# Half of the output projection done inside the attention stage, with gate and residual stored, and the loads of that stage spread

## The chip, the cores and the metric

One Trainium2 chip, 8 cores, each of which runs the whole layer on one of the 8 batch elements with no exchange between them. The metric is the device time in microseconds of the slowest core. The kernel before takes 2550.7 us (median of 3 executions, 2550.2 to 2859.67).

## What is computed

`x` is [4096, 1024] per core. The reference, cut to what matters here:

```
h      = modulate(rms_norm(x), sh1, sc1)
q_a, k_a, v_a, qk_m, v_m, o_m, gates = split(h @ w_in)
y_attn = axial_gqa_attention(q_a, k_a, v_a)          # 8 heads of 64, 512 columns
y_mem  = bidirectional_mlstm(qk_m, v_m, o_m, gates)  # 4 heads of 128, 512 columns
mix    = concat(y_attn, y_mem) @ w_out               # [4096, 1024] @ [1024, 1024]
x      = x + g1 * mix                                # g1: a row of 1024, from c @ w_ada
h      = modulate(rms_norm(x), sh2, sc2)
ffn    = (silu(h @ w_gate) * (h @ w_up)) @ w_down    # hidden 2816
out    = rms_norm(x + g2 * ffn)
```

The product with `w_out` sums over 1024 rows: the first 512 belong to `y_attn`, the other 512 to `y_mem`.

## The kernel before, in words

Three stages follow one another on every engine. Stage 1 (0 to about 490 us of the span) normalises x and makes the input projection, stage 2 (about 490 to 1494 us) runs attention with the mLSTM beside it, and stage 5 (from there to the end) makes the output projection and the FFN in 8 blocks of 512 tokens (`tb`), each of 4 token tiles of 128 (`tt` from 0 to 31).

**Stage 2** is 512 steps T. In each, TensorE does two key tiles of 128 keys for one pair of heads and 512 queries: `scores(2T+3)`, `weigh(2T)`, `weigh(2T+1)`, `scores(2T+4)` (L909 and L928), and then at most one piece of other work, the filler. ScalarE does nothing but the exponentials (L1066), two a step. Scores go to two PSUM buffers of two banks each: `scores(g)` waits for the exponential of g-2, and the exponential of g waits for `scores(g)`. What the filler is, `fill_at(T)` says: from T = 4 on, steps go in threes ("both", "none", "third") and an item I of the mLSTM takes one such group, so T = 4 + 3I. In "both" run the second half of item I-1 and the first of item I; in "none" nothing; in "third" what the dictionary `third` holds for I: transposes of keys (kt_b, kt_f), of the finished mLSTM output (yt), of the finished attention output (turn_o, 4 transposes), or one of 8 pieces of the remaining adaLN product (ada_row, 8 matmuls of 512 columns at L118, and ada_col, 4 small fp32 matmuls that each show as 2 records at L124). Fillers use the PSUM banks ps[7] and ps[5] in turn (`FBs`), and their readers on VectorE follow in the same order.

`turn_o(o)` transposes the output of 2 heads for 512 tokens; VectorE copies it to `yst[o % 2]` (L1105) and SyncE stores it to the scratch tensor `mix_s` (L744), as it stores the mLSTM's output. Four of them (o = 4qb to 4qb+3) make one block of 512 tokens. SyncE's queue is an order written out by hand over T, but it waits for nothing that ties it to T: it runs ahead until a wait on a free buffer holds it. So the two loads of `load_bw` and the three of `load_out` (256 KB each) are issued together, once in 8 items. On GpSimd's queue go the weight loads for adaLN (`load_wa`), 44 casts of the FFN weights to bf16 scratch (`cast_ffn`, L840) at every eighth step, and from step 389 on the four loads of `wo`. The gate row g1 (and g2) is written to scratch (L795) at T = 300 and read back broadcast over the partitions (L798, L799) at T = 330.

In the last 16 steps `first_proj` does the output projection of tile 0, one matmul a step (L1026).

**Stage 5**: `load_mix` brings the 8 x 128 rows of a block of `mix_s` into `mb` (1 MB) and `out_proj(tt)` does 2 halves of 8 matmuls (L1376). For tiles 4 to 31 it stands between the down projections (L1397) of the block before. Per tile VectorE does `residual1`: two multiplications by g1 from PSUM (L1491), one addition of x (L1494), which `load_x5` brings from the input.

## Time and profile before

| | |
|---|---|
| median of 3 executions | 2550.7 us |
| the profiled execution | 2561.04 us, of which the span of its slowest core (5) is 2559.4 us |
| spans of the 8 cores in it | 2534.6 to 2559.4 us |
| granted TensorE clock, mean | 0.976 to 0.982 of full speed |
| busy on core 5 | PE 2286.6 us, ACT 1359.6, DVE 1052.4, POOL 446.8 |
| chain that ended last | PE 58%, ACT 29%, issue 7% |

All rows further down are of core 5 in that one execution. "Idle before" is the time for which an engine had nothing in it just before an instruction, and `<-` names what ended it; "issue" stands for time in which the profile shows nothing that the engine waited for.

### The profile page before, as it was taken

The numbers are of one execution on the slowest core, as the hardware profiler recorded it, in microseconds if no ns is written. First come the engines' busy times: TensorE is split into PE (matmuls) and PEld (weight loads), VectorE is DVE, ScalarE is ACT, GpSimd is POOL, SyncE is SP. The second block draws the span as 40 slices with busy tenths as digits, with TensorE's granted clock in tenths as the row PEclk, the third lists the DMA queues.
The fourth block names the chain that finished last, engine by engine and source line by source line (L and its number), as shares of the span: only waits on it lengthen the run. The fifth ranks groups of instructions, "written<-read, shape, count | busy, mean of one in ns | idle before, by whom it ended". The sixth has DMA issues, their size and how long they took to land.

```text
span 2559.4 us, 53353 instructions; the slowest of 8 cores (2534.6 to 2559.4 us)
## 1 busy us (share of the span) xinstructions
PE 2286.6 (89%) x19094; PEld 1186.5 (46%) x19094; DVE 1052.4 (41%) x1988; ACT 1359.6 (53%) x1739; POOL 446.8 (17%) x724
## 2 busy tenths in 40 slices
PE   3899999877788888887888789999999999999996
PEld 1444444444455555454555444444444444444442
DVE  1765665211245555555544332424242414251522
ACT  0345544699899899998999951212121212121210
POOL 1333332101133332232221200101010101010100
PEclk8999999999999999999999999999999999999998
DMA  9633331502454453453321164343535352525251
GB/s 168 150 80 83 95 97 42 124 18 51 65 98 85 78 89 76 58 81 83 76 51 39 41 153 147 107 148 112 152 108 156 104 160 100 164 96 168 90 141 41
DMA packets 135343, 254.32 MB, mean 99 GB/s; under 512 B 17520, under 2 KB 53616, under 8 KB 133872
## 3 DMA queue, kind: packets, MB, share of 16 engines
q1 hardware_dynamic: 116096, 196.24, 27.6%
q0 software_dynamic: 18992, 54.67, 12.1%
q8 instruction: 161, 2.64, 0.4%
q14 instruction: 94, 0.77, 0.1%
HBM read 242.55 MB, written 57.71 MB: 117 GB/s over the span
## 4 chain that ended last, share of the span: by engine, by line
PE 58%; ACT 29%; issue 7%; DVE 2%; DMA 2%; ACTq 1%; another core or an unknown queue 0%; POOL 0%; SPq 0%; DVEq 0%; POOLq 0%
ACT s_PT L1066 27%; PE psall L1424 12%; PE psall L1430 12%; PE psall L1397 12%; PE psall L367 5%; PE psall L1376 4%; PE psall L385 2%; PE psall L909 2%; PE psall L398 2%; PE psall L374 2%; PE psall L928 1%; DMA s_xt<-x 1%; PE psall L403 1%; PE psall L118 1%; ACTq L1065 1%
## 5 line engine op out<-in xcount | busy, mean ns | idle before, releaser
L1066 ACT ACTIVATE s_PT<-psall 128x1024 bf16<-128x1024 f32 x1024 | 947.0, 1092 | 54.2 <-PE psall L909 46.9
L909 PE MATMUL psall<-s_q_t,s_KT 64*128 64x512 bf16 x2048 | 408.2, 392 | 155.5 <-ACT s_PT L1066 143.7
L928 PE MATMUL psall<-s_Vaug,s_PT 128*128 128x65 bf16 x8192 | 348.7, 196 | 15.3 <-issue 14.2
L1476 ACT ACTIVATE s_sg<-psall 128x512 f32<-128x512 f32 x176 | 104.9, 596 | 469.8 <-PE psall L1424 469.8
L928 PEld LDWEIGHTS psall<-s_Vaug,s_PT 128*128 128x128 bf16 x8192 | 285.6, 99 | 132.0 <-issue 131.8
L1424 PE MATMUL psall<-s_KT,s_wgt 128*128 128x512 bf16 x1408 | 334.3, 380 | 2.6 <-ACT s_KT L1463 2.6
L1430 PE MATMUL psall<-s_KT,s_wut 128*128 128x512 bf16 x1408 | 333.9, 380 | 0.0
L1397 PE MATMUL psall<-s_wdT,s_hid 128*128 128x512 bf16 x1408 | 309.8, 379 | 0.9 <-DVE s_hid L1544 0.9
L1544 DVE TENSOR_TENSOR s_hid<-s_sg,psall 128x512 bf16<-128x512 f32 x176 | 120.9, 687 | 456.7 <-PE psall L1430 456.7
L909 PEld LDWEIGHTS psall<-s_q_t,s_KT 64*128 64x128 bf16 x2048 | 111.2, 93 | 292.8 <-issue 254.0
L1424 PEld LDWEIGHTS psall<-s_KT,s_wgt 128*128 128x128 bf16 x1408 | 138.0, 98 | 169.6 <-issue 4.5
L1430 PEld LDWEIGHTS psall<-s_KT,s_wut 128*128 128x128 bf16 x1408 | 138.1, 98 | 167.4 <-issue 2.2
L1397 PEld LDWEIGHTS psall<-s_wdT,s_hid 128*128 128x128 bf16 x1408 | 137.4, 98 | 165.7 <-issue 1.4
L852 POOL TENSOR_SCALAR s_Cf<-s_Pf,s_EG 128x129 bf16<-128x129 f32 x124 | 89.2, 719 | 527.3 <-DVE s_Pf L1133 473.4
L367 PE MATMUL psall<-s_hT,s_win 128*128 128x512 bf16 x768 | 171.9, 380 | 3.7 <-ACT s_so_st L505 3.7
L1150 DVE COPY s_Hraw<-psall 128x258 f32<-128x258 f32 x128 | 54.5, 426 | 191.8 <-PE psall L978 176.3
L1331 POOL TENSOR_SCALAR s_ss<-s_ss 128x1 f32<-128x1 f32 x32 | 6.2, 195 | 676.5 <-ACT s_junk L1456 676.5
L367 PEld LDWEIGHTS psall<-s_hT,s_win 128*128 128x128 bf16 x768 | 74.8, 98 | 93.4 <-issue 8.5
L1376 PE MATMUL psall<-s_wo,s_mb 128*128 128x512 bf16 x496 | 111.9, 379 | 1.6 <-DVE s_Osb L1090 1.6
L1456 ACT ACTIVATE s_junk<-s_x 128x1024 bf16<-128x1024 f32 x32 | 33.9, 1058 | 142.0 <-DVE s_x L1494 142.0
L1143 DVE SCALAR_TENSOR_TENSOR s_Pb<-s_Pb,s_EG,psall 128x129 f32<-128x129 f32 x120 | 41.6, 346 | 93.8 <-PE psall L955 93.8
L385 PE MATMUL psall<-s_raw,s_Dg 128*128 128x512 bf16 x320 | 74.7, 378 | 5.1 <-DVE s_v_st L553 3.9
(176 smaller groups left out, 2405.1 us busy)
## 6 DMA issues: line engine op xcount, KB each, us to landing
s_wgt<-wg_s SPq DMA_DIRECT2D x176, 256.0 KB, 3.0
s_wut<-wu_s SPq DMA_DIRECT2D x176, 256.0 KB, 2.9
s_xt<-x SPq DMA_DIRECT2D x62, 512.0 KB, 6.9
s_xt<-w_ada POOLq DMA_DIRECT2D x32, 256.0 KB, 6.5
s_QK<-qk_s SPq DMA_DIRECT2D x32, 256.0 KB, 7.0
s_mb<-mix_s SPq DMA_DIRECT2D x8, 1024.0 KB, 5.4
out<-s_Osb POOLq DMA_DIRECT2D x16, 512.0 KB, 3.0
out<-s_x2b POOLq DMA_DIRECT2D x16, 512.0 KB, 3.0
```

The source lines that it names most:

```text
L367: mm = pe.matmul(ps[4 + n % 2][:, :], win[:, k, FMC + f * 128:FMC + (f + 1) * 128], hT[tb % 2][:, k, :], start=(k == 0), stop=(k == 7))
L385: mm = pe.matmul(ps[6 + m % 2][:, :], Dg[:, f, k5, :], raw[b % 2][:, f, k5:k5 + 512], start=(k5 == 0), stop=(k5 == 4))
L852: pool.tensor_scalar(Cf[:, (i + 1) % 4, :], Pf[i % 2][:], EG[:, 0, i, j:j + 1], 0.0, op0=ALU.mult, op1=ALU.add).then_inc(pool_cf, 1)
L909: mm = pe.matmul(ps[2 * sl + e][:, :], KT[hp:hp + 64, kt * 128:(kt + 1) * 128], q_t[qb % 2][hp:hp + 64, pr, :], start=True, stop=True)
L928: mm = pe.matmul(ps[4 + 2 * e][:, qs * 65:(qs + 1) * 65], PT[g % 6][:, e * 512 + qs * 128:e * 512 + (qs + 1) * 128], Vaug[:, kt, e, :], st ...
L1066: act.activation(out=PT[g % 6][:], in_=psall[:, sl * 1024:(sl + 1) * 1024], func=AF.Exp, scale=0.125).then_inc(act_exp, 1)
L1376: mm = pe.matmul(ps[bank][:, :], mb[:, k, ti * 128:(ti + 1) * 128], wo[:, k, hf_ * 512:(hf_ + 1) * 512], start=(k == 0), stop=(k == 7))
L1397: mm = pe.matmul(ps[4 + hf_][:, :], hid[:, j, ti * 128:(ti + 1) * 128], wdT[:, j, hf_ * 512:(hf_ + 1) * 512], start=(j == 0), stop=(j == N ...
L1424: mm = pe.matmul(bg[:, :], wgt[n % 4][:, k * 128:(k + 1) * 128], h2T[:, k, :], start=(k == 0), stop=(k == 7))
L1430: mm = pe.matmul(bu[:, :], wut[n % 4][:, k * 128:(k + 1) * 128], h2T[:, k, :], start=(k == 0), stop=(k == 7))
L1476: act.activation(out=sg[n % 2][:], in_=ps[2 * (j % 2)][:, :], func=AF.Silu).then_inc(act_sg, 1)
L1544: dve.tensor_tensor(out=hid[:, j, :], in0=sg[n % 2][:], in1=ps[2 * (j % 2) + 1][:, :], op=ALU.mult).then_inc(dve_hid, 1)
```

## The change

- `half_proj`: for tiles 0 to 27 (7 of 8 blocks) the 4 matmuls over the attention half of `w_out` are done inside stage 2, straight from `yst`, 56 pieces (tile, half of the columns) of 4 matmuls of 512 columns. Each is the filler of a "none" step, at the items that `half_at` gives: at every second item for blocks 1 to 5, at every item for blocks 0 and 6; the first at T = 122, the last at T = 482. 30 of them have a "third" piece in the step behind them, which then also waits for `dve_half`.
- VectorE multiplies each by g1 into `pg` (128 x 512), GpSimd adds it to a tile of x in `xm` (two buffers, the later `x2b` and `fngb`), SyncE loads those tiles of x and stores the sums to the scratch tensor `xa_s`: 28 loads and 28 stores of 512 KB.
- Stage 5 reads `xa_s` in place of x for these tiles, loads only the mLSTM half of `mb`, and does 4 matmuls in place of 8 in each half of `out_proj`; `first_proj` shrinks from 16 to 8 steps. Block 7 is as before.
- `yst` has 8 buffers; the attention output of blocks 0 to 6 is no longer stored to `mix_s` (28 stores of 128 KB less).
- `load_bw` and `load_out` are cut into their single transfers, one in each of five items following one another, and each waits for `pe_S >= 2T`, so that SyncE keeps to T. The casts are halved (88, every fourth step). `wo` is loaded at T = 5 to 29. The g1 row is written at T = 107 and broadcast at T = 109, g2 stays, `fngb` is loaded at T = 497, behind the last store of `xa_s`.

The added and removed lines (indentation cut by 16, unchanged lines left out):

```
+NH = 7
+    xa_s = nc.dram_tensor("xa_s", [NH * 512, D], F32).ap()
-yst = [sb(p2, "yst%d" % i, [128, 512], BF16) for i in range(2)]
+yst = [sb(p2, "yst%d" % i, [128, 512], BF16) for i in range(4, 8)]
+yst = [sbA("yst%d" % i, [128, 512], BF16) for i in range(4)] + yst
+xm = [x2b, fngb]
+pg = [sb(pA, "pg%d" % i, [128, 512], F32) for i in range(2)]
-yst_out, y4_out, wcast = sems("yst_out", 2), sems("y4_out", 2), sem("wcast")
+yst_out, y4_out, wcast = sem("yst_out"), sems("y4_out", 2), sem("wcast")
+xm_in, xa_out, pe_half, dve_half, pool_half = sems("xm_in", 2), sems("xa_out", 2), sem("pe_half"), sem("dve_half"), sem("pool_half")
-FP = 495
+FP = 503
-store_at = {}
+turn_at = {}
-    while fill_at(T)[0] != "third" or fill_at(T)[1] in third or (T >= FP and fill_at(T)[1] % 2):
+    while fill_at(T)[0] != "third" or fill_at(T)[1] in third or (T >= FP - 8 and fill_at(T)[1] % 2):
-    store_at[T + 2] = o
+    turn_at[o] = T
+half_at, I = {}, 38
+for n in range(8 * NH):
+    qb = n // 8
+    I += 2 if n % 8 and 0 < qb < NH - 1 else 1
+    while T0 + 3 * I + 1 <= turn_at[4 * qb + 3]:
+        I += 1
+    half_at[I] = n
+half_T = {n: T0 + 3 * I + 1 for I, n in half_at.items()}
+    elif I in half_at:
+        pe.wait_ge(dve_half, half_at[I] + 1)
-    sp.dma_start(out=mix_s[pr * 128:(pr + 1) * 128, qb * 512:(qb + 1) * 512], in_=yst[o % 2][:]).then_inc(yst_out[o % 2], 16)
+    sp.dma_start(out=mix_s[pr * 128:(pr + 1) * 128, qb * 512:(qb + 1) * 512], in_=yst[o % 8][:]).then_inc(yst_out, 16)
+def load_xm(tt):
+    if tt >= 2:
+        sp.wait_ge(xa_out[tt % 2], 16 * (tt // 2))
+    sp.dma_start(out=xm[tt % 2][:], in_=x_d[tt * 128:(tt + 1) * 128, :]).then_inc(xm_in[tt % 2], 16)
+def store_xa(tt):
+    sp.wait_ge(pool_half, 2 * tt + 2)
+    sp.dma_start(out=xa_s[tt * 128:(tt + 1) * 128, :], in_=xm[tt % 2][:]).then_inc(xa_out[tt % 2], 16)
-    def load_bw(G):
+    def load_kb(G):
+    def load_vb(G):
+        j, q, s = G // 4, 3 - G % 4, G % 3
-    def load_out(og):
+    def load_qk(og, part):
-        if og >= 3:
+        if og >= 3 and part == 0:
-        sp.dma_start(out=QK[s][:, 0], in_=qk_s[j][:, q * 1024:(q + 1) * 1024]).then_inc(out_in[s], 16)
-        sp.dma_start(out=QK[s][:, 1], in_=qk_s[4 + j][:, q * 1024:(q + 1) * 1024]).then_inc(out_in[s], 16)
+        sp.dma_start(out=QK[s][:, part], in_=qk_s[4 * part + j][:, q * 1024:(q + 1) * 1024]).then_inc(out_in[s], 16)
+    def load_vo(og):
+        j, q, s = og // 4, og % 4, og % 3
-        if T in store_at:
-            store_y(store_at[T])
+        for o in range(4 * NH, 31):
+            if T == turn_at[o] + 2:
+                store_y(o)
+        if T == 80:
+            for tt in range(2):
+                load_xm(tt)
+        for tt in range(4 * NH):
+            if T == half_T[2 * tt + 1] + 2:
+                store_xa(tt)
+                if 1 <= tt and tt + 1 < 4 * NH:
+                    load_xm(tt + 1)
-        if T == 300:
-            sp.wait_ge(ada_mod, 12)
-            for i in range(2):
-                sp.dma_start(out=gv_s[i].rearrange("(k p) -> p k", p=128), in_=modT[:, 16 + 24 * i:24 + 24 * i], allow_slow_non_contiguous=True).then_inc(gv_out, 16)
+        if T in (107, 300):
+            i = T // 300
+            sp.wait_ge(ada_mod, 6 + 6 * i)
+            sp.dma_start(out=gv_s[i].rearrange("(k p) -> p k", p=128), in_=modT[:, 16 + 24 * i:24 + 24 * i], allow_slow_non_contiguous=True).then_inc(gv_out, 16)
+        if T == 109:
+            sp.wait_ge(gv_out, 16)
+            sp.dma_start(out=g1b[:], in_=gv_s[0:1, :].broadcast_to([128, 1024])).then_inc(g1_in, 16)
-            sp.dma_start(out=g1b[:], in_=gv_s[0:1, :].broadcast_to([128, 1024])).then_inc(g1_in, 16)
-            sp.dma_start(out=fngb[:], in_=fng_d).then_inc(fng_in, 16)
-                sp.dma_start(out=xt5[:, i * 1024:(i + 1) * 1024], in_=x_d[i * 128:(i + 1) * 128, :]).then_inc(x5_in[i], 16)
+                sp.wait_ge(xa_out[i], 16)
+                sp.dma_start(out=xt5[:, i * 1024:(i + 1) * 1024], in_=xa_s[i * 128:(i + 1) * 128, :]).then_inc(x5_in[i], 16)
+            sp.wait_ge(y4_out[0], 16 * 7)
+            sp.dma_start(out=mb[:, 4:8, :], in_=mixv[:, 4:8, 0:512]).then_inc(mb_in, 16)
+        if T == 497:
-                sp.wait_ge(yst_out[i], 16 * 2)
-            sp.wait_ge(y4_out[0], 16 * 7)
-            sp.dma_start(out=mb[:], in_=mixv[:, :, 0:512]).then_inc(mb_in, 16)
-        if T == 497:
-            sp.wait_ge(wcast, 16 * 44)
+                sp.wait_ge(xa_out[i], 16 * 2 * NH)
+            sp.dma_start(out=fngb[:], in_=fng_d).then_inc(fng_in, 16)
+            sp.wait_ge(wcast, 16 * 88)
-        if kind == "both" and I % 8 == 4:
-            G = (I + 12) // 8
-            if G < 16:
-                load_bw(G)
-            if 4 <= G < 20:
-                load_out(G - 4)
+        if kind == "both":
+            G, part = (I + 4) // 8 + 1, (I + 4) % 8
+            if part < 5:
+                sp.wait_ge(pe_S, 2 * T)
+            if G < 16 and part == 0:
+                load_kb(G)
+            if 2 <= G < 16 and part == 1:
+                load_vb(G)
+            if 4 <= G < 20 and part in (2, 3):
+                load_qk(G - 4, part - 2)
+            if 4 <= G < 20 and part == 4:
+                load_vo(G - 4)
-    def cast_ffn(i):
-        rs, src, dst = slice(i // 2 * 128, i // 2 * 128 + 128), (wg_d, wu_d)[i % 2], (wg_s, wu_s)[i % 2]
+    def cast_ffn(i, half):
+        r0 = i // 2 * 128 + 64 * half
+        rs, src, dst = slice(r0, r0 + 64), (wg_d, wu_d)[i % 2], (wg_s, wu_s)[i % 2]
-            pool.wait_ge(wcast, 16 * 44)
+            pool.wait_ge(wcast, 16 * 88)
-        if T % 8 == 5 and 4 <= T // 8 < 48:
-            cast_ffn(T // 8 - 4)
-        if T % 8 == 5 and 48 <= T // 8 < 52:
-            load_wo(T // 8 - 48)
+        if T % 4 == 1 and 8 <= T // 4 < 96:
+            cast_ffn(T // 8 - 4, T // 4 % 2)
+        if T % 8 == 5 and T // 8 < 4:
+            load_wo(T // 8)
+        if kind == "none" and I in half_at:
+            n = half_at[I]
+            tt, hs = n // 2, slice(n % 2 * 512, n % 2 * 512 + 512)
+            pool.wait_ge(dve_half, n + 1)
+            pool.wait_ge(xm_in[tt % 2], 16 * (tt // 2 + 1))
+            pool.tensor_tensor(out=xm[tt % 2][:, hs], in0=xm[tt % 2][:, hs], in1=pg[n % 2][:], op=ALU.add).then_inc(pool_half, 1)
-    pool.wait_ge(wcast, 16 * 44)
+    pool.wait_ge(wcast, 16 * 88)
-        if I - 1 in third:
+        if I - 1 in third or I - 1 in half_at:
-        if I <= NI:
+        if I in half_at:
+            pe.wait_ge(dve_half, half_at[I] + 1)
+        elif I <= NI:
+    def half_proj(I):
+        n = half_at[I]
+        tt, hf_ = n // 2, n % 2
+        qb, ti = tt // 4, tt % 4
+        wait_second_read(I - 1)
+        if n == 0:
+            pe.wait_ge(wo_in, 64)
+        pe.wait_ge(dve_yst, 4 * qb + 4)
+        for k in range(4):
+            mm = pe.matmul(FBs[(I - 1) % 2][:, :], yst[(4 * qb + k) % 8][:, ti * 128:(ti + 1) * 128], wo[:, k, hf_ * 512:(hf_ + 1) * 512],
+                           start=(k == 0), stop=(k == 3))
+        mm.then_inc(pe_half, 1)
-        hf_, k = m // 8, m % 8
+        hf_, k = m // 4, 4 + m % 4
-            pe.wait_ge(wo_in, 64)
-        if m == 8:
+        if m == 4:
-        mm = pe.matmul(ps[7 - 2 * hf_][:, :], mb[:, k, 0:128], wo[:, k, hf_ * 512:(hf_ + 1) * 512], start=(k == 0), stop=(k == 7))
+        mm = pe.matmul(ps[7 - 2 * hf_][:, :], mb[:, k, 0:128], wo[:, k, hf_ * 512:(hf_ + 1) * 512], start=(k == 4), stop=(k == 7))
+            elif kind == "none" and I in half_at:
+                half_proj(I)
-        if FP <= T < FP + 16:
+        if FP <= T < FP + 8:
-    if o >= 2:
-        dve.wait_ge(yst_out[o % 2], 16 * (o // 2))
-    dve.tensor_copy(yst[o % 2][:], bank[:, 0:512]).then_inc(dve_yst, 1)
+    if o >= 8:
+        dve.wait_ge(pe_half, 8 * (o // 4 - 1))
+    dve.tensor_copy(yst[o % 8][:], bank[:, 0:512]).then_inc(dve_yst, 1)
+            elif kind == "none" and I in half_at:
+                n = half_at[I]
+                if n == 0:
+                    dve.wait_ge(g1_in, 16)
+                dve.wait_ge(pe_half, n + 1)
+                if n >= 2:
+                    dve.wait_ge(pool_half, n - 1)
+                dve.tensor_tensor(out=pg[n % 2][:], in0=FBs[(I - 1) % 2][:, :], in1=g1b[:, n % 2 * 512:n % 2 * 512 + 512], op=ALU.mult).then_inc(dve_half, 1)
+    eng.wait_ge(pe_half, 8 * NH)
+    eng.wait_ge(pool_half, 8 * NH)
-    sp.dma_start(out=x_at(tt), in_=x_d[tt * 128:(tt + 1) * 128, :]).then_inc(x5_in[x_slot(tt)], 16)
+    if tt < 4 * NH:
+        sp.wait_ge(xa_out[tt % 2], 16 * (tt // 2 + 1))
+    sp.dma_start(out=x_at(tt), in_=(xa_s if tt < 4 * NH else x_d)[tt * 128:(tt + 1) * 128, :]).then_inc(x5_in[x_slot(tt)], 16)
-        if tb == 1:
-            for i in range(2):
-                sp.wait_ge(yst_out[i], 16 * 16)
-        sp.dma_start(out=mb[:], in_=mixv[:, :, tb * 512:(tb + 1) * 512]).then_inc(mb_in, 16)
+        k0 = 4 if tb < NH else 0
+        if tb == NH:
+            sp.wait_ge(yst_out, 16 * (32 - 4 * NH))
+        sp.dma_start(out=mb[:, k0:8, :], in_=mixv[:, k0:8, tb * 512:(tb + 1) * 512]).then_inc(mb_in, 16)
-            for k in range(8):
+            k0 = 4 if tb < NH else 0
+            for k in range(k0, 8):
-                               start=(k == 0), stop=(k == 7))
+                               start=(k == k0), stop=(k == 7))
```

## Rows read from the trace of the kernel before

**Rows 1.** The page's first line.

```profile
span 2559.4 us, 53353 instructions; the slowest of 8 cores (2534.6 to 2559.4 us)
```

**Rows 2.** Busy time by stretch: us, then each engine, clock, DMA share, GB/s.

```profile
757.00:955.00 198.00, 168.54 (x2393) 102.50 (x2391) 104.70 (x253) 183.39 (x199) 68.17 (x106) 0.97 0.50 87
1185.00:1375.00 190.00, 158.96 (x2376) 96.72 (x2377) 95.59 (x231) 189.56 (x207) 50.52 (x68) 1.00 0.25 59
1465.00:1505.00 40.00, 35.26 (x385) 18.47 (x386) 12.29 (x19) 30.41 (x36) 5.34 (x11) 1.00 1.03 210
1525.00:2540.00 1015.00, 1013.43 (x4861) 465.94 (x4859) 342.00 (x441) 190.42 (x320) 60.68 (x148) 1.00 0.41 126
```

**Rows 3.** The chain of waits in stage 5: start us, us, what.

```profile
1606.31 3.45 PE psall L1376 x16
```

**Rows 4.** Timeline, a "none" and a "both" step: start us, us, engine, instruction [idle before].

```profile
901.09 0.39 PE L909 MATMUL psall<-s_q_t,s_KT 64*128 64x512 bf16 x2
...
902.00 0.39 PE L909 MATMUL psall<-s_q_t,s_KT 64*128 64x512 bf16 x2 [0.52 <-ACT s_PT L1066]
...
902.92 0.39 PE L909 MATMUL psall<-s_q_t,s_KT 64*128 64x512 bf16 x2
...
903.25 0.23 PE L973 MATMUL psall<-s_Vo,s_Sm 128*128 128x129 bf16 x1
...
903.84 0.39 PE L909 MATMUL psall<-s_q_t,s_KT 64*128 64x512 bf16 x2
```

**Rows 5.** Timeline, an ada_row and an ada_col filler with what follows.

```profile
641.10 1.89 PE L118 MATMUL psall<-s_xt,s_cond 128*1 128x512 bf16 x8
...
642.92 0.39 PE L909 MATMUL psall<-s_q_t,s_KT 64*128 64x512 bf16 x2
...
643.46 5.61 ACT L1066 ACTIVATE s_PT<-psall 128x1024 bf16<-128x1024 f32 x6 [1.00 <-PE psall L909]
...
647.71 1.05 PE L124 MATMUL psall<-s_ones_f,s_mrow 1*128 1x1 f32 x8
...
648.69 0.39 PE L909 MATMUL psall<-s_q_t,s_KT 64*128 64x512 bf16 x2
...
649.23 1.02 ACT L1066 ACTIVATE s_PT<-psall 128x1024 bf16<-128x1024 f32 x1 [0.16 <-PE psall L909]
```

**Rows 6.** Lines of VectorE and GpSimd: busy us, mean ns | idle before.

```profile
L1491 DVE TENSOR_TENSOR s_x<-psall,s_g1b 128x512 f32<-128x512 f32 x64 | 44.1, 690 | 53.9 <-PE psall L1376 38.9 <-PE psall L1026 15.0
L883 POOL TENSOR_TENSOR s_hb<-s_hf 128x1024 f32<-128x1024 f32 x16 | 30.2, 1885 | 17.0 <-DVE s_hf L1210 17.0
```

**Rows 7.** Timeline around one stall of TensorE.

```profile
676.47 0.73 PE L928 MATMUL psall<-s_Vaug,s_PT 128*128 128x65 bf16 x10 [5.22 <-issue]
...
677.90 1.94 ACT L1066 ACTIVATE s_PT<-psall 128x1024 bf16<-128x1024 f32 x2 [5.64 <-PE psall L909]
```

**Rows 8.** Timeline of SyncE's queue: a burst of loads, and the g1/g2 write.

```profile
654.95 2.01 SPq L756 DMA_DIRECT2D s_Kb<-qk_s  x1
...
1073.64 12.25 SPq L795 DMA_DIRECT2D gv_s<-s_modT  x2
```

**Rows 9.** Waits in stage 2, 495 to 1500 us: us in total, times, longest.

```profile
ACT s_PT L1066 <- PE psall L909: 46.9, 47, 6.2
```

**Rows 10.** DMA in stage 2: traffic, then issues by line, us to landing.

```profile
DMA packets 34074, 71.19 MB, mean 71 GB/s; under 512 B 6054, under 2 KB 10922, under 8 KB 33219
...
s_xt<-x SPq DMA_DIRECT2D x2, 512.0 KB, 5.0
...
s_g1b<-gv_s SPq DMA_DIRECT2D x1, 512.0 KB, 15.4
```

**Rows 11.** Timeline at the passage to stage 5, VectorE behind `out_proj(1)`.

```profile
1496.30 0.69 DVE L1491 TENSOR_TENSOR s_x<-psall,s_g1b 128x512 f32<-128x512 f32 x1 [0.63 <-PE psall L1376]
...
1498.03 0.69 DVE L1491 TENSOR_TENSOR s_x<-psall,s_g1b 128x512 f32<-128x512 f32 x1 [1.03 <-PE psall L1376]
```

More of the change, by code:

```diff
@@ L783, in sp_stage2 @@
                     sp.wait_ge(pool_kv, 2 * NT)
-                    load_bw(0)
+                    load_kb(0)
+                    load_vb(0)
                     load_q(1)
-                    load_bw(1)
+                    load_kb(1)
+                    load_vb(1)
                     for T in range(NS):
-                        if T in store_at:
-                            store_y(store_at[T])
+                        for o in range(4 * NH, 31):
[9 more added lines that the diff above has]
+                                    load_xm(tt + 1)
                         if T % 64 == 2 and 2 <= T // 64 + 1 < NB:
                             load_q(T // 64 + 1)
-                        if T == 300:
-                            sp.wait_ge(ada_mod, 12)
-                            for i in range(2):
-                                sp.dma_start(out=gv_s[i].rearrange("(k p) -> p k", p=128), in_=modT[:, 16 + 24 * i:24 + 24 * i], allow_slow_non_contiguous=True).then_inc(gv_out, 16)
+                        if T in (107, 300):
[5 more added lines that the diff above has]
+                            sp.dma_start(out=g1b[:], in_=gv_s[0:1, :].broadcast_to([128, 1024])).then_inc(g1_in, 16)
                         if T == 330:
                             sp.wait_ge(gv_out, 32)
-                            sp.dma_start(out=g1b[:], in_=gv_s[0:1, :].broadcast_to([128, 1024])).then_inc(g1_in, 16)
                             sp.dma_start(out=g2b[:], in_=gv_s[1:2, :].broadcast_to([128, 1024])).then_inc(fng_in, 16)
-                            sp.dma_start(out=fngb[:], in_=fng_d).then_inc(fng_in, 16)
                         if T == 350:
```

## The prediction

> **What bounds the kernel now.** I read the page first, then the busy times by stretch, then the timeline of single steps, then the waits and the DMA view. Two stages matter, and they have different limits. From 1525 us to the end TensorE is busy 1013.43 of 1015.00 us and no other engine half as long: every matmul that leaves this stretch shortens the run by its full duration [rows 2]. In the attention stage the limit is ScalarE where nothing disturbs it: 189.56 of 190.00 us busy from 1185 to 1375, TensorE 158.96 [rows 2]. But TensorE is tied to it step by step. In the timeline two steps run from 902.00 to 903.84, so 1.84 us a step for two exponentials. In the "none" step TensorE starts its last scores at 901.09 and the next ones at 902.00, after 0.52 us of idleness that ScalarE ends. In the "both" step it is at 902.92, the filler starts 0.33 later at 903.25, and the next scores come at 903.84: the filler has 0.59 us, and the seven small matmuls there fill it exactly [rows 4]. So what a "none" step offers is 0.59 us, and no step further on gives back what is late, since ScalarE has no spare time to catch up in.
>
> What an overlong filler does is in the trace too. ada_row takes 1.82 us from its first matmul to the next scores (641.10 to 642.92), 1.23 us too long, and ScalarE idles 1.00 us. ada_col takes 0.98 us (647.71 to 648.69), 0.39 too long, and ScalarE idles 0.16 [rows 5]. Back to back its exponentials overlap in this view (six take 5.61 us where one takes 1.02), so its idle time understates the delay: it is nearer to the 0.39 than to the 0.16.
>
> The third thing is stalls. In the attention stage ScalarE waited 46.9 us for scores, 47 times, the longest 6.2 us [rows 9]. At most 8 x 1.00 + 8 x 0.16 = 9.3 us of it are the ada fillers. The rest comes mostly from few long holes, like the one at 671 us: TensorE idles 5.22 us with nothing that it waits for ("issue"), ScalarE 5.64 us [rows 7], 16 us after SyncE issued the first of five loads in a row [rows 8]. The granted clock says what comes after: mean 0.97 from 757 to 955 us against 1.00 in the undisturbed stretch, with ScalarE busy 183.39 of 198.00 us against all of the time [rows 2]; at 1.2 GHz TensorE can't keep up with ScalarE.
>
> **The change, part by part.** Durations are of the profiled execution, 2561.04 us, whose span is 2559.4 [rows 1]. It stands 10.3 us above the median of 2550.7, which is the time that I forecast against.
>
> *Taken from stage 5.* Tiles 4 to 27 are 24 tiles with 8 matmuls fewer each. Sixteen take 3.45 us, so 0.2156 each [rows 3], together 24 x 8 x 0.2156 = **-41.4 us**. Nothing late takes its place: VectorE is busy 342.00 of 1015.00 us there [rows 2], its work per tile stays as it is, and between two out_proj stands a down projection of at least 22 matmuls, 4.7 us, in which its two multiplications of 0.69 us [rows 6] are done. DMA in this stretch sheds 7 times half a megabyte and has a share of 0.41 [rows 2].
>
> *The passage between the stages.* Tiles 1 to 3 lose 24 matmuls, 5.2 us of TensorE. VectorE waited for out_proj(1) 0.63 and 1.03 us [rows 11]; behind that its own chain sets the pace. I take -1.7, bounds 0 and -5.2. The eight matmuls that first_proj loses stood singly in gaps that they didn't fill: 0. `fngb`, 512 KB more in the crowded 40 us ahead (DMA share 1.03, 210 GB/s [rows 2]), takes 512 / 210 = 2.5 us of transfer time; the x tiles behind it are used only after out_proj(2), so 0, at most +2.5.
>
> *half_proj.* 4 x 0.2156 = 0.86 us, and 0.09 from the last matmul to the scores, as behind ada_row (1.82 - 8 x 0.2156 = 0.10). That is 0.95 in a place for 0.59: 0.36 us late, 56 times, **+20.2 us**. From below: at ScalarE's idle time of the nearest filler, 0.16 for 0.98 us, 56 x 0.16 = 9. From above: no slack at all, 56 x 0.86 = 48.3. I take 0.36, since ada_col, only 0.03 us longer, gives 0.39 by TensorE's clock and 0.16 by ScalarE's.
>
> *VectorE.* 56 multiplications of 0.69 us [rows 6], 38.6 us over the 360 steps from T = 122 to 482 (some 660 us), in which it is busy about half the time [rows 2]. Its own time costs nothing. What is queued behind the new wait for `pe_half`: the read of the next "third" piece, then the copies of the next item. 30 pieces have a "third" filler in the next step, which waits for `dve_half`. It begins 1.24 us (0.91 + 0.33) after half_proj ends, VectorE needs 0.69, so the cover is half a microsecond. Where an output copy or the six operations of `finish` part 0 stand before it, it is gone: about six places at up to 1 us. I take +2, bounds 0 and 6. *GpSimd* adds 512 columns in about half of 1.885 us [rows 6] and is busy 68.17 of 198 us; the halved casts double their issues to 88. Its state products (L852, L858) stand behind the new waits for `xm_in`; they have more than two steps, 3.7 us. In blocks 0 and 6 x is asked for some 2.5 steps, 4.6 us, before its use and lands after 5.0 us [rows 10], covered by that slack: 0, at most +1 for each of 6 such tiles.
>
> *The g1 row.* Its write occupies SyncE's queue for half of 12.25 us [rows 8], the broadcast lands after 15.4 us [rows 10]. From T = 105, when g1 is there, to VectorE's first use at T = 123 are 18 steps, 33 us, against 21.5: 0. If that cover goes, VectorE, then TensorE, stand for the rest once, at most 10 us.
>
> *The queues.* Traffic in stage 2 rises from 71.19 MB [rows 10] by 56 x 0.52 - 28 x 0.13 = 25.7 MB. In the new order a store and a load of 512 KB go out one after the other once in 2 items (11 us), where before five loads of 256 KB went once in 8 items (44 us). 1.05 MB in 11 us is 95 GB/s on top of the 87 that the stretch from 757 to 955 carries with a share of 0.50 [rows 2]. Against this stand two things. The 1.3 MB bursts are taken apart, the casts halved, and the three broadcasts no longer go together. And from 1465 to 1505 us, at a share of 1.03, TensorE still was busy 35.26 of 40.00 us [rows 2]: a full DMA alone does not make the holes. The pot is 46.9 - 9.3 = 38 us. I take a fifth of it back, **-8 us**, between -38 (all gone) and +35 (as much again).
>
> The holes are TensorE standing with nothing to wait for, and if that is the fetch of its instructions, late behind data, then taking bursts apart helps and new data hurts. The Trainium skill, "Runtime: NRT & Kernel Launch", section Instruction fetch mechanics, says that an engine fetches its next block of instructions by DMA while it executes the current one, which is mostly hidden. By that rule the term is 0 instead of -8; the 5.22 us of the row speak against "hidden" if they are a fetch, which this view can't tell.
>
> **Sum.** 2561.0 - 41.4 - 1.7 + 20.2 + 2 - 8 = 2532.1 for this execution, less 10.3 for the median: 2521.8, forecast **2522 us**, 1.1% faster.
>
> **The rivals.**
> - *A: the holes go.* Spreading is the real gain. For it: the one burst shown comes 16 us ahead of its hole. Against it: the new traffic. 2522 + 8 - 38 = 2492.
> - *F: the holes stay as they are.* They come from something that the loads don't touch, or gain and loss cancel: 2522 + 8 = 2530. For it: the full DMA from 1465 to 1505 did not stop TensorE. Against it: the holes come by several microseconds, which no engine's work explains. The rule of the skill named above leads here.
> - *B: the added traffic makes holes of its own.* For it: a pair of transfers every 11 us, in the stretch that already has the lowest clock. Half as much again as the pot: 2522 + 8 + 19 = 2549.
> - *C: no slack in the "none" steps.* The scores that wait for ScalarE need the PSUM bank at once, and each piece costs its 0.86: 2522 + 28 = 2550. Against it: the 0.52 us idle and both ada fillers.
> - *D, the other side: a hole at every second added pair.* Place: TensorE's issue in steps 122 to 482. Price 5.64 us of ScalarE [rows 7], 14 times = 79: 2522 + 8 + 79 = 2609. It decides from about 13 of the 28 pairs on, where 2530 passes 2601. Against it: all 47 waits of the stage together came to 46.9 us before [rows 9].
> - *E: a late load stands in the chain* (g1 row, x tiles of blocks 0 and 6), 10 us and 6 x 1 us from the parts above, the change then not running as laid out: 2522 + 16 = 2538.
>
> **How the numbers follow.** Forecast 0.34 (its own range 2511, with the 9 us bound of half_proj, to 2530), F 0.20, A 0.16, B 0.13, C 0.07, E 0.06, D 0.04. The range 2497 to 2554 takes in F, B, C and E and leaves out most of A and all of D, under 2 in 10. Over 2% (51 us, about what can be told from no change) faster lies below 2499.7: most of A, 0.13. Over 2% slower lies above 2601.7: 0.04. Within: 0.83.
>
> **What would show it.** Right: L1376 with 280 matmuls at 0.216; a step with half_proj 0.3 to 0.4 us longer than the one before it; ScalarE's waits for L909 up by about 20 us in steps of a few tenths; fewer holes over 1.5 us. Wrong: a step with half_proj no longer than others, or 0.8 us longer; TensorE idle at "third" behind half_proj by more than 0.5 us on average; more or longer "issue" holes and a mean clock below 0.97 between T = 122 and 482; a hole in FFN blocks at out_proj.

## The result, and the profile after

The changed kernel takes 2529.45 us (median of 5 executions, 2527.79 at the least); the kernel before, run beside it, 2556.53, 2550.2 at the least. Its time is 0.990 of the time before (95% interval 0.9876 to 0.9924): 1% faster, less than the 2% that count as a difference here. Forecast were 2522 us within 2497 to 2554. Some executions of both kernels ran disturbed, at a lower clock, and the ratios here leave them out. The page of after begins, beside [rows 1]:

```profile
span 2526.3 us, 54028 instructions; the slowest of 8 cores (2508.4 to 2526.3 us)
```

Busy time by stretch of after (us of each engine, then granted clock, DMA share, GB/s), beside [rows 2]; the first one was not shown of before:

```profile
690.00:760.00 70.00, 53.24 (x690) 31.46 (x687) 29.38 (x76) 53.13 (x57) 19.67 (x35) 0.93 0.70 78
1185.00:1375.00 190.00, 167.90 (x2389) 98.56 (x2387) 107.42 (x245) 187.26 (x203) 65.49 (x82) 1.00 0.30 85
1525.00:2520.00 995.00, 981.17 (x4700) 450.12 (x4698) 345.59 (x444) 194.09 (x325) 83.29 (x152) 1.00 0.41 127
```

From 690 to 760 us ScalarE, which sets the pace here, works 53.13 of 70 us, at a clock of 0.93. The same stretch of before:

```profile
690.00:760.00 70.00, 60.60 (x847) 36.74 (x846) 30.12 (x84) 65.53 (x72) 19.16 (x37) 0.98 0.44 80
```

Twelve microseconds more were lost there, while the first half_proj runs at 737.5 us only; two stops of ScalarE, here called holes, at 698 and 715 us make 11 of them. Further on, from 1185 to 1375, ScalarE was nearly always busy before [rows 2] and idles 2.7 us now: there the half_proj steps are. The groups of instructions of after, the new out_proj, half_proj, its multiplication and its addition (busy us, mean ns of one | idle before, by whom):

```profile
L1462 PE MATMUL psall<-s_wo,s_mb 128*128 128x512 bf16 x280 | 65.3, 379 | 1.6 <-DVE s_Osb L1163 1.6
L1086 PE MATMUL psall<-s_wo,s_yst 128*128 128x512 bf16 x224 | 57.9, 381 | 1.0 <-DVE s_Hraw L1223 1.0
L1317 DVE TENSOR_TENSOR s_pg<-psall,s_g1b 128x512 f32<-128x512 f32 x56 | 38.6, 690 | 24.2 <-PE psall L1086 24.1
L932 POOL TENSOR_TENSOR s_x2b<-s_x2b,s_pg 128x512 f32<-128x512 f32 x28 | 36.0, 1286 | 28.8 <-DVE s_pg L1317 17.7 <-DMA s_x2b<-x 11.0
```

ScalarE's waits for scores on the slowest core, 485 to 1505 us (us in total, times, longest), beside [rows 9], and the traffic, beside [rows 10]:

```profile
ACT s_PT L1139 <- PE psall L966: 52.8, 89, 8.4
```

```profile
DMA packets 38552, 94.78 MB, mean 94 GB/s; under 512 B 7152, under 2 KB 7920, under 8 KB 36988
```

By stages (slowest core of each execution): from the first FFN matmul to the end 1045.1 us before, 1003.2 after (-41.9). Of this, 3.9 us lie at the very end, behind the last store to `out`: its issue stands 13.6 us before the end of the program before, 9.7 after, the same on nearly every core. From the last exponential to that matmul 22.2, then 20.1 (-2.1). From the first exponential to the last 1002.3, then 1012.1 (+9.8). Measured as what 1024 exponentials take beyond 1024 x 0.914 us, the attention stage loses 52.8 us on the mean core before (43 to 66) and 68.2 after (62 to 76). This "excess" is used below, since it sees all eight cores; it holds the holes, but the late steps behind long fillers too.

One half_proj step of after, in the timeline. Between the last two scores stand 1.30 us, where a step without work has 0.91, so the next scores come 0.97 us after half_proj began, as forecast:

```profile
1277.47 0.39 PE L966 MATMUL psall<-s_q_t,s_KT 64*128 64x512 bf16 x2
...
1278.39 0.39 PE L966 MATMUL psall<-s_q_t,s_KT 64*128 64x512 bf16 x2
...
1278.72 1.04 PE L1086 MATMUL psall<-s_wo,s_yst 128*128 128x512 bf16 x4
1279.69 0.39 PE L966 MATMUL psall<-s_q_t,s_KT 64*128 64x512 bf16 x2
```

Over all 56 such steps the exponentials start 0.37 us later than the step before (median; 0.00 in the same steps of before), 19.2 to 19.9 us a core. And this is the hole that nobody had forecast, on core 2 of after, behind the broadcast of the g1 row:

```profile
702.15 0.33 SPq L839 DMA_DIRECT2D s_g1b<-gv_s  x1
...
703.55 7.25 SPq L785 DMA_DIRECT2D s_Vb<-vm_s  x1
...
721.47 0.93 PE L985 MATMUL psall<-s_Vaug,s_PT 128*128 128x65 bf16 x14 [14.26 <-issue]
...
723.10 1.02 ACT L1139 ACTIVATE s_PT<-psall 128x1024 bf16<-128x1024 f32 x1 [14.76 <-PE psall L966]
```

What SyncE had waited for, on core 2, 660 to 740 us (us, times, longest):

```profile
SPq L838 <- DMA gv_s<-s_modT: 11.3, 1, 11.3
```

SyncE stands 11.3 us until the written row has landed, the next v load then holds its queue for 7.25 us, and TensorE and ScalarE stop for 14 us, TensorE with nothing that it waits for ("issue"). Such holes, 7 to 15 us in all, begin at 696 to 718 us on every core. On core 2 the hole comes behind the broadcast and the load; on core 3 one of 8.45 us begins 7 us before the write has landed, with no other issue of SyncE since:

```profile
693.58 0.38 SPq L836 DMA_DIRECT2D gv_s<-s_modT  x1
722.73 0.33 SPq L839 DMA_DIRECT2D s_g1b<-gv_s  x1
```

```profile
724.08 1.02 ACT L1139 ACTIVATE s_PT<-psall 128x1024 bf16<-128x1024 f32 x1 [8.45 <-PE psall L966]
```

The holes of before at about 850, 910 and 1150 us are gone. One at 834 to 840 us, 2.1 to 5.2 us long, is new on five cores. In all, ScalarE's idle times of over 1.5 us in this stage come to 21.8 us on the mean core before and 19.9 after, 6.2 of them a core both times: moved, not fewer.

### The profile page after: what moved, and what is told of

It is laid out like the page before. It is cut to its first block, busy times and chain, and to the rows that moved or that the text cites. A ratio compares the mean times of both kernels' runs of the same rounds, so it can differ in the third digit from the quotient of the medians.

```text
span 2526.3 us, 54028 instructions; the slowest of 8 cores (2508.4 to 2526.3 us)
## 1 busy us (share of the span) xinstructions
PE 2280.9 (90%) x19094; PEld 1173.7 (46%) x19094; DVE 1095.7 (43%) x2044; ACT 1365.5 (54%) x1739; POOL 560.8 (22%) x824
## 4 chain that ended last, share of the span: by engine, by line
PE 63%; ACT 22%; issue 7%; DVE 4%; DMA 3%; POOL 1%; ACTq 1%; DVEq 0%; SPq 0%; another core or an unknown queue 0%; POOLq 0%
ACT s_PT L1139 20%; PE psall L1510 12%; PE psall L1516 12%; PE psall L1483 10%; PE psall L369 5%; PE psall L966 5%; PE psall L985 4%; PE psall L387 2%; PE psall L1086 2%; PE psall L400 2%; PE psall L376 2%; DMA out<-s_x2b 2%; PE psall L1462 2%; DMA s_xt<-x 1%; PE psall L405 1%
## 5 line engine op out<-in xcount | busy, mean ns | idle before, releaser
L1139 ACT ACTIVATE s_PT<-psall 128x1024 bf16<-128x1024 f32 x1024 | 952.6, 1066 | 58.4 <-PE psall L966 52.8
L1416 POOL TENSOR_SCALAR s_ss<-s_ss 128x1 f32<-128x1 f32 x32 | 14.7, 461 | 628.3 <-ACT s_junk L1542 628.1
L1422 POOL TENSOR_SCALAR s_ss<-s_ss 128x1 f32<-128x1 f32 x32 | 18.3, 573 | 307.9 <-ACT s_junk L1542 307.9
L909 POOL TENSOR_SCALAR s_Cb<-s_Pb,s_EG 128x129 bf16<-128x129 f32 x124 | 47.4, 382 | 166.6 <-DVE s_Pb L1216 141.6
L1542 ACT ACTIVATE s_junk<-s_x2b 128x1024 bf16<-128x1024 f32 x16 | 16.9, 1057 | 119.6 <-DVE s_x2b L1608 119.6
```

The lines of the kernel that those rows point to most:

```text
L1139: act.activation(out=PT[g % 6][:], in_=psall[:, sl * 1024:(sl + 1) * 1024], func=AF.Exp, scale=0.125).then_inc(act_exp, 1)
L1542: act.activation(out=junk[:], in_=src, func=AF.Square, accum_out=(ss if kind == 5 else ss3)[:, tt:tt + 1]).then_inc(act_sq5, 1)
```

## The experiments

Three questions: what does the spread of the loads bring, where do the new holes come from, and does half_proj cost what its length says? The kernel before, run beside them, took at the least 2548.38, 2545.35, 2542.11 and 2544.75 us in the four groups, and after was measured in a fifth, beside a kernel before of 2550.2 us at the least; so times of different groups compare to some 5 to 8 us. Ratios are to the kernel before of the same group, with their 95% interval.

**The spread, undone and alone.** e1_bursts is after with the five loads in one burst again:

```diff
-    if part < 5:
-        sp.wait_ge(pe_S, 2 * T)
-    if G < 16 and part == 0:
-        load_kb(G)
-    if 2 <= G < 16 and part == 1:
-        load_vb(G)
...
+    if part == 0:
+        if G < 16:
+            load_kb(G)
+            load_vb(G)
+        if 4 <= G < 20:
+            load_qk(G - 4, 0)
...
```

> The changed kernel, with one part undone: the five loads of the mLSTM (256 KB each) go out together once in 8 items, as before the change, and SyncE isn't held to T. Theory S (taking the bursts apart is worth something): the ratio to the kernel before goes up from 0.990 to 0.994 to 1.00, and long holes at TensorE come back near 850 and 910 us. Theory N (the spread of the loads is worth nothing): ratio 0.990 within 0.002, and holes of the same number and length as in the changed kernel.

Measured: 2540.22 us, 11 above after, and excess 81.5 us against 68.2. Holes of 5 to 8 us are back at 814 to 823 us on seven cores, and of 4.2 to 7.1 us near 870 on four: theory S. e2_spreadonly is before with the spread loads and halved casts and nothing else of the change, and e11_wholecasts the same with whole casts:

> The kernel before, with only the loads of the mLSTM spread over five items and the FFN casts halved; no half_proj, g1 and g2 as before. Theory S: ratio 0.993 to 0.998, the holes at 850 and 910 us shorter or gone, that at 1070 to 1100 us unchanged (it comes from the g1/g2 write). Theory N: ratio 1.000 within 0.002.

> e2 with the casts of the FFN weights whole again (44 of 128 rows in place of 88 of 64), the loads of the mLSTM spread. Theory L (the bursts of loads make the holes): equal to e2 within 3 us, 2530 us. Theory C (the casts' 16 KB packets do): half or more of e2's gain goes, 2540 to 2550 us.

Measured: 2530.34 us for e2, against 2548.38 of the kernel before beside it, so -18, and 2535.79 for e11, 0.9938 [0.9914, 0.9962]. ScalarE's waits (their rows of e2 and of e11), against 46.9 us, 47 times, before [rows 9]:

```profile
ACT s_PT L1080 <- PE psall L923: 19.3, 28, 2.4
```

```profile
ACT s_PT L1079 <- PE psall L922: 19.8, 27, 2.5
```

The excess is 33.9 us on the mean core in e2 and 34.3 in e11, against 52.8: the spread of the loads alone takes 19 us of the excess, the casts nothing in this measure. Of the 5 us between the two medians the traces show 3.6 at the end of the program: behind the last store of `out` pass 13.6 us with whole casts (before and e11) and 10.0 with halved ones (e2), on every core. So the halved casts shorten the run where no prediction looked; why, is open. In e2 the holes left in the middle of the stage, 1.6 to 4.4 us, lie at 1054 to 1073 us, where the g1/g2 rows are written.

**The g1 row and the traffic.** e4_nog1row leaves out the early write of the g1 row, and takes as `g1b` plain rows of an input:

```diff
-    if T in (107, 300):
+    if T == 300:
...
-    sp.wait_ge(gv_out, 16)
-    sp.dma_start(out=g1b[:], in_=gv_s[0:1, :].broadcast_to([128, 1024])).then_inc(g1_in, 16)
+    sp.dma_start(out=g1b[:], in_=fng_d).then_inc(g1_in, 16)
```

> The changed kernel without the write of the g1 row at T = 107; at T = 109 g1b is filled with 512 KB of plain rows (the final gain) in its place, so the gate is not the reference's. Theory G (the 4-byte write behind the holes at 700 to 717 us): those holes, 3 to 15 us on every core, go, and the ratio falls to 0.985 to 0.988. Theory B (they come from the loads in the stretch, whatever g1 does): holes of the same length stay, ratio 0.990 within 0.002.

e5_notraffic leaves out 26 loads and 26 stores of the residual tiles in attention, so that GpSimd adds onto what is in the buffers:

```diff
-    store_xa(tt)
-    if 1 <= tt and tt + 1 < 4 * NH:
-        load_xm(tt + 1)
+    if tt >= 4 * NH - 2:
+        store_xa(tt)
```

> The changed kernel without the traffic of the residual: x is loaded into the two buffers once and stored twice, GpSimd adds to them all the same, stage 5 reads x; 26 loads and 26 stores of 512 KB less, and the residual isn't the reference's. Theory T (the added traffic makes holes of its own, by my forecast up to 19 us): ratio 0.983 to 0.987. Theory F (the added traffic costs nothing): ratio 0.990 within 0.002.

Measured: 2514.54 us without the g1 row, 15 below after, and the holes at 697 to 718 are gone from every core; 2521.29 without the traffic, 8 below after, and there those holes stay (4 to 10 us a core), while the one at 835 goes. The excess is 55.5 and 60.4 us. The waits of the two, of e5 also those that the profile ascribes to no engine of the core ("remote"):

```profile
ACT s_PT L1138 <- PE psall L965: 42.0, 86, 3.4
```

```profile
ACT s_PT L1137 <- PE psall L964: 29.3, 80, 2.6
ACT s_PT L1137 <- remote: 15.2, 3, 8.8
```

With the g1 row gone the longest wait is 3.4 us, against 8.4 in after; with the traffic gone long ones remain, up to 9.5 us on core 6 at 710 us (on the core shown two of 3 us at 700 and 707, and 8.8 us at 1070, at the write of the g2 row). So it is the row that makes the long holes. (The totals are of one core each and mix with half_proj's tenths.)

**The same row, written otherwise.** e7_rows is after with all that it computes. VectorE copies the eight columns of g1 (and g2) and transposes them in 32 x 32 squares, and SyncE writes 4 x 8 pieces of 128 bytes in place of 1024 single elements:

```diff
-    sp.dma_start(out=gv_s[i].rearrange("(k p) -> p k", p=128), in_=modT[:, 16 + 24 * i:24 + 24 * i], allow_slow_non_contiguous=True).then_inc(gv_out, 16)
+    for b in range(4):
+        sp.dma_start(out=gv_s[i].rearrange("(k b p) -> b k p", b=4, p=32)[b], in_=vgT[i][32 * b:32 * b + 8, :]).then_inc(gv_out, 16)
...
+    dve.tensor_copy(vg[i][:, 0:8], modT[:, 16 + 24 * i:24 + 24 * i]).then_inc(dve_vg, 1)
+    dve.wait_ge(dve_vg, 3 + 2 * i)
+    dve.transpose(out=vgT[i][:], in_=vg[i][:]).then_inc(dve_vg, 1)
```

> The changed kernel with the g1 and the g2 row written another way: VectorE transposes them in 32 x 32 blocks first, so that each goes out as 32 rows of 128 bytes in 4 transfers and not as 1024 single elements; the broadcasts are as before. Theory G (the element-wise write is behind the holes at 700 to 717 us and at 1075): they go, ratio 0.982 to 0.985, as without the g1 row (2507 to 2515 us). Theory R (it is the broadcast, or the loads around it): holes of the same length, ratio 0.990 within 0.002.

Measured: 2506.1 us, 0.9821 [0.9799, 0.9843], 23 below after. Its waits, and the write on SyncE's queue (timeline, core 4):

```profile
ACT s_PT L1143 <- PE psall L970: 33.6, 82, 3.8
```

```profile
694.90 1.43 SPq L840 DMA_DIRECT2D gv_s<-s_vgT  x4
```

Same content, same place in the program, same broadcast behind it; only the pieces are larger, and the holes at 697 to 718 and at 1075 us are gone. Excess 48.1 us, against 68.2. What differs is not how long the write holds the queue (one took 0.38 us in after; the 12.25 us for two in [rows 8] are of one core, on others it was 1 to 8), but how long it is under way: from its issue to that of the broadcast, which waits for it, pass 11.7 to 29.1 us on the eight cores of after and 2.9 to 3.3 in e7. The late landing also pushes the broadcast and two loads together (702.15, 702.63 and 703.55 us above; 695.93, 699.75 and 705.19 on core 2 of e7), so part of the 23 us may be theirs. The write alone is enough, though: e2 and e10 below differ by nothing but the form of the rows, in e2 the next load is issued 12 us or more behind the writes, most of the holes begin before it, and the excess falls from 33.9 us in e2 to 25.2 in e10. e12_rows_notraffic is e7 without the residual traffic, which it leaves out as e5 does:

> e7 (rows of 128 bytes) without the traffic of the residual, as in the run without traffic before: x loaded once into each buffer and stored once, stage 5 reads x, so the residual isn't the reference's. Theory T (the traffic costs its 8 us by delaying TensorE's instructions in the first block, whoever wrote the rows): 2497 to 2500 us, ratio 0.978 to 0.980. Theory X (it cost only because it met the element-wise write): equal to e7, 2506 us, ratio 0.982.

Measured: 2501.76 us, 0.9776 [0.9703, 0.9849], 4 below e7, between what the two theories gave and less than groups differ by: whether traffic costs more beside element-wise writes stays open.

**half_proj's length.** e3_fewer leaves out the third, or third and fourth, of half_proj's matmuls (2 in even pieces, 3 in odd ones), to see where its cost begins:

```diff
-    for k in range(4):
+    nk = 2 + n % 2
+    for k in range(nk):
```

> The changed kernel, with 2 matmuls in each half_proj of the left half of the columns and 3 in that of the right half, in place of 4 (so part of the output projection is left out). Theory L (the place is 0.59 us long, and 0.09 us pass from the last matmul to the scores): steps with 2 (0.52 us) no longer than others, steps with 3 (0.74) longer by 0.15, against 0.37 with 4. Theory C (no slack): 0.43 and 0.65 longer.

Measured over all its steps: with 2 matmuls +0.00 us, with 3 +0.154, with 4 (after) +0.37. A knee, as 0.59 us of room makes it: 3 x 0.216 + 0.09 = 0.74 is 0.15 too long. ScalarE's waits in e3 are half as many as the 89 of after, the even pieces' having gone:

```profile
ACT s_PT L1140 <- PE psall L966: 47.2, 44, 5.4
```

The time was 2527.72 us in its one run, hardly under after: about 15 us of late steps had gone, and the excess fell by 6 only (62.2). Idle times of over 1.5 us came to 23.3 us here against 19.9, and from the first FFN matmul on it took 1007.6 us on the mean core against 1001.8; why, this one run doesn't say.

e6_quarters makes the pieces fit without leaving anything out: 256 columns in every "none" step for 22 tiles (88 pieces), the long pieces for the other 6 (12), and e8_both is e6 with e7's rows:

```diff
-    for n in range(8 * NH):
+    for n in range(NP):
...
-    mm = pe.matmul(FBs[(I - 1) % 2][:, :], yst[(4 * qb + k) % 8][:, ti * 128:(ti + 1) * 128], wo[:, k, hf_ * 512:(hf_ + 1) * 512],
+    mm = pe.matmul(FBs[(I - 1) % 2][:, 0:wd_], yst[(4 * qb + k) % 8][:, ti * 128:(ti + 1) * 128], wo[:, k, c0:c0 + wd_],
```

> The changed kernel with the same products cut so that they fit: tiles 2 to 23 as four pieces of 256 columns each (4 matmuls, 0.43 us and 0.09 behind, under the 0.59 us of a none step), one in every none step, tiles 0, 1 and 24 to 27 as pieces of 512 columns as before: 88 short and 12 long pieces. Theory L (the cost of half_proj is its overlength alone): 44 x 0.37 = 16 us less than the changed kernel, 2513 us; a step with a short piece is as long as one without. Theory C (each piece costs its own duration): no gain, ratio 0.990. Theory W (more pieces, more waits for VectorE at the next filler): slower than the changed kernel.

> The two together. If both theories (G, L) hold and don't share a gain: 2529 - 16 - 15 = 2498 us, ratio 0.977 to 0.981.

Measured: 2529.87 us for e6, 0.9912 [0.9879, 0.9945], no better than after; 2505.04 for e8, 0.9812 [0.9787, 0.9838], no better than e7. The steps did what they should: short pieces +0.005 us, long ones +0.30 to 0.37. The gain was spent elsewhere; the timeline of e6 on core 0 shows one such place:

```profile
840.14 0.61 PE L1093 MATMUL psall<-s_wo,s_yst 128*128 128x256 bf16 x4
...
841.75 1.23 DVE L1285 TENSOR_TENSOR s_hf<-s_Hraw,s_rr 128x1024 f32<-128x1024 f32 x1
...
842.89 0.42 DVE L1325 TENSOR_TENSOR s_pg<-psall,s_g1b 128x256 f32<-128x256 f32 x1
...
843.57 1.89 PE L120 MATMUL psall<-s_xt,s_cond 128*1 128x512 bf16 x8 [1.58 <-DVE s_pg L1325]
...
845.93 2.86 ACT L1146 ACTIVATE s_PT<-psall 128x1024 bf16<-128x1024 f32 x3 [2.72 <-PE psall L973]
```

VectorE runs `finish` part 0 first and empties the piece's bank at 843.3; ada_row, which needs that bank, starts 1.58 us late, and ScalarE stands 2.72 us. Such a wait of 2.6 us stands once on each core of after, at about 743 us, and five or six times, mostly 2.5 to 3 us, in e8. e9_later is e8 with that part of `finish` two steps later, behind the reader of the piece:

```diff
+    if I < NI and I % 8 == 0:
+        finish(I)
...
-    if fin_item(T) is not None:
+    if fin_item(T) is not None and not (I < NI and I % 8 == 0):
```

> e8 (short pieces and rows of 128 bytes) with VectorE's six operations of finish part 0 moved from behind the both step to the third step of the same item, so that they stand behind the reader of the piece. Theory W (what ate the gain of the short pieces is TensorE's wait at the next filler for VectorE, 1.6 us at each ada_row and 0.5 to 1.5 at some others, because finish part 0 stands ahead of the piece's reader): those waits go, 8 to 14 us less than e8, 2491 to 2497 us, ratio 0.975 to 0.978. Rival (the gain went into DMA or clock, the more pieces the busier the queues): same as e8, 0.981.

Measured: 2497.45 us, 0.9789 [0.9752, 0.9826], the fastest version of the study. It is 8 below e8, which was measured in another group, and the intervals of the two ratios overlap; but the waits of 1.6 us are gone, and the excess is 39.7 against 47.7 in e8.

```profile
ACT s_PT L1150 <- PE psall L977: 27.8, 47, 2.6
```

**All but half_proj.** e10_nohalf is before with spread loads, halved casts and the rows of 128 bytes; the out-projection stays whole in stage 5:

> The kernel before with the spread loads and halved casts, and the g1 and g2 rows written in rows of 128 bytes at their old place; no half_proj. It is the comparison for e7 that tells what half_proj and the residual's traffic are worth without holes. By my sum (41.4 + 2 from stage 5 and the passage, less 56 x 0.37 and up to 8 for the traffic) it should stand 14 to 23 us above e7, at 2520 to 2529 us, ratio 0.988 to 0.992. If the holes at 1060 us do not come from the element-wise write, it equals e2 (2530 us).

Measured: 2520.89 us, 0.9879 [0.9831, 0.9928], excess 25.2. More than half of the 52.8 us of before could be had without moving a matmul:

```profile
ACT s_PT L1084 <- PE psall L927: 14.4, 25, 2.1
```

Against e7 (2506.1) it says what moving the out-projection is worth by itself: 15 us, by two groups whose intervals just overlap. By the traces of the mean core it is 39 us less behind the last exponential (1063.3 and 1024.0) and 23 us more of excess.

## Why the prediction was right, and where not

- **Stage 5**, -41.4: the stage is 41.9 us shorter, with 280 matmuls left and no new wait at them (L1462 waits 1.6 us in all). But 3.9 us of this are those behind the last store of `out`, of which the prediction knew nothing; the matmuls gave 38. The agreement within half a microsecond is luck. **Passage**, -1.7: measured -2.1.
- **half_proj**, 56 x 0.36 = 20.2: measured 19.2 to 19.9 us a core, 0.97 us per place where 0.95 stood, and the knee of e3 confirms the room of 0.59. ScalarE's idle time would have given 9; its starts, not its idle time, were the right measure. Rival C fell, since two matmuls cost nothing. The sign that ScalarE's waits would rise by about 20 us did not come (52.8 against 46.9), since the same run lost long waits by the spread.
- **VectorE**, +2: within its bounds. Its one place of size is ada_row with `finish` in front, 2.6 us of ScalarE in place of 1.0; e6 and e9 show that this price is real, and that it rises once the pieces before it no longer leave slack.
- **GpSimd**, 0: its addition takes 1.29 us for 512 columns, not half of 1.885 (0.94), and no engine was seen waiting for it. A wrong size without effect.
- **The g1 row**, 0, "at most 10 us" once: this is the step that failed. I asked only whether the row comes in time. It does: nothing waits for `g1b`, though from the write's issue to the landing of the broadcast it took 26 to 39 us, not 21.5. What its write costs is holes in engines that have nothing to do with it, 15 us of the time (e4), and 23 with the g2 row (e7). The trace of before showed the sign: around its two writes, issued at 1059 to 1074 us, stand holes of 1.4 to 8.3 us at 1065 to 1100 us on each of its eight cores. The change moves half of that write 370 us forward, with two loads right behind it.
- **The queues**, -8: the spread of the loads alone took 19 us of excess (e2), more than twice the term. The traffic put back some 3 to 8, which the term held too, so the whole came to -11 to -15.

The attention stage adds up in excess on the mean core: before 52.8; the spread -18.9 (to e2, 33.9); half_proj about +19.5; traffic +3.4 (e7 48.1 less e10 25.2, less 19.5; e12 gave 4 us); and for the early g1 row what is left of after's 68.2, +11.4. Together +15.4. The prediction had 20.2 + 2 - 8 = +14.2 for the stage. So two terms were mis-sized in opposite directions: the queues gave 3 to 8 us more than the 8 that I took, and the g1 row cost 11 to 15 where I had nothing. The total came near because they cancelled; that is luck. The shares of the sum depend on its order: taken out of after one at a time, the spread is worth 13.3 us of excess (e1), the g1 row 12.7 (e4) and the traffic 7.8 (e5). In time, the change gained 21 us against the median of 2550.7 that I forecast from (forecast: 29), and some 25 by the ratio to the runs beside it.

Of the rivals, **F** (the holes stay, or gain and loss cancel) named 2530 us and is nearest to the measured 2529.45. Its second form is much of what happened: spread, traffic and g1 row together come to -4.1 us, between its 0 and the -8 of the forecast, and the sign "fewer holes over 1.5 us" did not come. **A** was right that the spread is a gain of its own, **B** that the traffic costs, each with half its price or less, and **E** had the g1 row as a late load, which it was not. None named the write.

What is a hole? TensorE stands with nothing to wait for, in the midst of DMA. The DMA records of the traces say more. Among them are transfers of kind "instruction", 16 KB each on queue 8, about 100 in this stage. Before has 28 "issue" idle times of TensorE over 1.5 us between 520 and 1490 us, all cores together: 26 of them end 1.3 to 1.7 us after such a transfer has ended, where a moment taken at random lies within 3 us behind one in 3 cases of 10. In after it is 15 of 18, within 0.8 to 1.9 us. In the long hole of core 2 the one transfer begins at 714.8 us and takes 5.28 us, where the median is 0.93 (DMA view, 708 to 722 us: transfers, MB, share of 16 engines):

```profile
q8 instruction: 1, 0.02, 2.4%
```

So these holes are most likely TensorE waiting for its next instructions. No run changed the fetch itself, and by what the DMA makes it late is not shown. The Trainium skill, "Runtime: NRT & Kernel Launch", section Instruction fetch mechanics, calls crossing from one block of instructions to the next mostly hidden. The traces agree for most of the transfers, and not for these: up to 14 us for one. Not all holes are of this kind. Those at 696 to 708 us, while the g1 row is being written, have no such transfer at their end, and VectorE and ScalarE stop and start together in them, as here on core 4; what holds them stays open.

```profile
708.20 0.76 DVE L1163 COPY s_Osb<-psall 128x260 f32<-128x260 f32 x2 [6.17 <-remote]
708.22 1.94 ACT L1139 ACTIVATE s_PT<-psall 128x1024 bf16<-128x1024 f32 x2 [3.43 <-remote]
```

## What to carry to other kernels

Before work is moved, take the time from the last instruction of a filler to the next one of the chain along with the filler's own, and try one with half its length: the knee shows the room. Ask of each DMA that is moved not only whether it comes in time, but what it does to everyone else while it runs, and write a row as a row, not element by element. Spread loads over the steps before looking for anything larger, and when a filler gets shorter, look at who empties its bank next.

## What the runs showed of the hardware

- A write of 1024 single elements of 4 bytes was under way for 11.7 to 29.1 us (after), the same row in 32 pieces of 128 bytes for about 3 us (e7, where both rows so written take 23 us from the kernel). The Trainium skill, "DMA: Bandwidth & Descriptors", section Why small descriptors are slow (HBM only), gives each descriptor a fixed cost beside its bytes; the trace agrees in direction. Other engines stopped for 7 to 15 us on every core meanwhile or just behind (after), and not in e7.
- Stops of TensorE with nothing to wait for ended 1.3 to 1.7 us behind a 16 KB transfer of kind "instruction" in 26 of 28 cases (before).
- Five loads of 256 KB in a row cost 11 to 19 us more than the same loads one in every third step (e1, e2), at the same bytes and a DMA share of about a half.
- GpSimd took 1.29 us for an addition of 128 x 512 f32, more than half of the 1.885 us of a multiplication of 1024 columns [rows 6].
